# The last two down products of the feed-forward stage by token tile, the last one unsplit

### Which function is being tuned?

```python
h = jnp.square(jax.nn.relu(h1 @ w_up + b_up))        # 256 x 4096
x2 = _layer_norm(ALPHA * h1 + h @ w_down, ln2_g, ln2_b)
# second block
h = rmsnorm(x2, attn_norm)                           # eps 1e-6
proj = jnp.einsum("bsd,de->bse", h, w_in)
```

### What does the change do?

In the code before, the last two down products follow one another: all of chunk 14, then all of chunk 15, both split, the last one by token tile. Now both are made tile by tile: for token tile 0 the split matmuls of chunk 14 and then plain float32 matmuls of chunk 15, which read the squared activations in `ffh` and the down weights in `weight_ring` as they are; then the same for tile 1. The high and low parts of chunk 15 (activations and down weights) are no longer made, and the slot of the ring that holds chunk 15 is free for the next load when the four sums are complete. The layer norm of a tile is made in two passes of 512 columns each, and the sum of squares as well: the first half gives a bias for the root of the second. The diagonal of tile 0 now stands on VectorE between the last add of tile 1 and the statistics of it.

```diff
--- before.py
+++ after.py
@@ -350,6 +350,8 @@
             def chunk_used(at):
 
                 name, i, _ = STREAM[at]
+                if name == "ffn" and i == FF // 256 - 1:
+                    return S["ffn_sums"], 2 * TT
                 if name == "ffn":
                     return S["wdn_split"], 2 * (i + 1)
                 if name == "u":
@@ -648,19 +650,8 @@
                                      lambda h: xs[:, h, k, :], k == 0, k == KT - 1)
                     last.then_inc(S["ffn_up"], 1)
 
-            def ffn_down(it, q, is_first=False, is_last=False):
+            def ffn_down(it, q, is_first=False):
                 pe.wait_ge(S["ffh_split"], it * SLOTS + (q + 1))
-                if is_last:
-
-                    pe.wait_ge(S["wdn_split"], it * (2 * SLOTS) + (2 * q + 2))
-                    for m in range(TT):
-                        for n in range(2):
-                            for k in range(2):
-                                last = three(ps[4 + 2 * m + n][:, :],
-                                             lambda h: ffs[:, q % 2, h, k * SEQ + m * P:k * SEQ + (m + 1) * P],
-                                             lambda h: dns[:, k, h, 512 * n:512 * n + 512], False, k == 1)
-                            last.then_inc(S["ffn_sums"], 1)
-                    return
                 for k in range(2):
                     pe.wait_ge(S["wdn_split"], it * (2 * SLOTS) + (2 * q + k + 1))
                     for m in range(TT):
@@ -669,6 +660,28 @@
                                          lambda h: ffs[:, q % 2, h, k * SEQ + m * P:k * SEQ + (m + 1) * P],
                                          lambda h: dns[:, k, h, 512 * n:512 * n + 512], is_first and k == 0, False)
                 last.then_inc(S["ffn_down"], 1)
+
+            def ffn_last_two_downs():
+
+                q, end = SLOTS - 2, turns * SLOTS
+                whole = ring[:, (CHUNK_AT["ffn", 0] + q + 1) % SLOTS, 2048:4096].rearrange("p (k n) -> p k n", k=2)
+                pe.wait_ge(S["ffh_split"], end - 1)
+                pe.wait_ge(S["wdn_split"], 2 * (end - 1))
+                for m in range(TT):
+                    for n in range(2):
+                        for k in range(2):
+                            three(ps[4 + 2 * m + n][:, :],
+                                  lambda h: ffs[:, q % 2, h, k * SEQ + m * P:k * SEQ + (m + 1) * P],
+                                  lambda h: dns[:, k, h, 512 * n:512 * n + 512], False, False)
+                    if m == 0:
+                        pe.wait_ge(S["ffh_half_ready"], end)
+                        pe.wait_ge(S["ffh_ready"], end)
+                    for n in range(2):
+                        for k in range(2):
+                            last = nc.tensor.matmul(ps[4 + 2 * m + n][:, :],
+                                                    ffh[:, (q + 1) % 2, k * SEQ + m * P:k * SEQ + (m + 1) * P],
+                                                    whole[:, k, 512 * n:512 * n + 512], start=False, stop=(k == 1))
+                        last.then_inc(S["ffn_sums"], 1)
 
             turns = FF // 256 // SLOTS
             ffn_first_up()
@@ -682,10 +695,11 @@
                 for q in range(SLOTS):
                     ffn_up(it, SLOTS + q + 1)
                     ffn_down(it, SLOTS + q)
-            for q in range(SLOTS):
-                if q < SLOTS - 1:
-                    ffn_up(turns - 1, q + 1)
-                ffn_down(turns - 1, q, is_last=q == SLOTS - 1)
+            for q in range(SLOTS - 2):
+                ffn_up(turns - 1, q + 1)
+                ffn_down(turns - 1, q)
+            ffn_up(turns - 1, SLOTS - 1)
+            ffn_last_two_downs()
 
 
             transposed("x2T", "x2_scale", tokA, rdiag)
@@ -1249,8 +1263,9 @@
                     act.wait_ge(S["ffn_up"], it * (2 * SLOTS) + (2 * q + m + 1))
                     A(ffr[:, q % 2, m * SEQ:(m + 1) * SEQ], ps[2 * (q % 2) + m][:, 0:SEQ], ACT.Relu,
                       bias=pcol[:, 0, bass.ds(it * (2 * SLOTS) + (72 + 2 * q + m), 1)]).then_inc(S["relu_ready"], 1)
-                if more:
-                    up_hi(it, q + 1)
+                if not more:
+                    return
+                up_hi(it, q + 1)
                 act.wait_ge(S["ffh_ready"], it * SLOTS + (q + 1))
                 A(ffs[:, q % 2, HI, :], ffh[:, q % 2, :], ACT.Copy).then_inc(S["ffh_hi"], 1)
 
@@ -1270,10 +1285,18 @@
             warm(ACT.Sqrt)
             for m in range(TT):
                 root_of(std[:, m:m + 1], mv3[:, m, 1:2], eps5, 1.0, "h2", m)
-                act.wait_ge(S["row_tile_ready"], m + 1)
-                A(tokB[:, m, :], tokA[:, m, :], ACT.Square, accum_out=ss[:, m:m + 1]).then_inc(S["act_sq"], 1)
+                for n in range(2):
+                    act.wait_ge(S["row_half_ready"], 2 * m + n + 1)
+                    A(tokB[:, m, 512 * n:512 * n + 512], tokA[:, m, 512 * n:512 * n + 512], ACT.Square,
+                      accum_out=ss[:, 2 * m + n:2 * m + n + 1]).then_inc(S["act_sq" if n else "half_sq"], 1)
+                    if n == 0:
+                        act.wait_ge(S["half_sq"], 2 * m + 1)
+                        A(ss[:, 4 + m:5 + m], ss[:, 2 * m:2 * m + 1], ACT.Identity, bias=eps6, scale=1.0 / D)\
+                            .then_inc(S["half_sq"], 1)
+                act.wait_ge(S["half_sq"], 2 * m + 2)
                 act.wait_ge(S["act_sq"], m + 1)
-                A(std[:, 2 + m:3 + m], ss[:, m:m + 1], ACT.Sqrt, bias=eps6, scale=1.0 / D).then_inc(S["x2_std"], 1)
+                A(std[:, 2 + m:3 + m], ss[:, 2 * m + 1:2 * m + 2], ACT.Sqrt, bias=ss[:, 4 + m:5 + m], scale=1.0 / D)\
+                    .then_inc(S["x2_std"], 1)
 
             def normed_T(name, c0, t0=0):
                 for t in range(t0, KT):
@@ -1789,8 +1812,9 @@
                     half = ffr[:, q % 2, m * SEQ:(m + 1) * SEQ]
                     V.tensor_tensor(ffh[:, q % 2, m * SEQ:(m + 1) * SEQ], half, half, ALU.mult)\
                         .then_inc(S["ffh_ready"] if m else S["ffh_half_ready"], 1)
-                if more:
-                    up_lo(it, q + 1)
+                if not more:
+                    return
+                up_lo(it, q + 1)
                 dve.wait_ge(S["ffh_hi"], it * SLOTS + (q + 1))
                 lo(ffs[:, q % 2, LO, :], ffh[:, q % 2, :], ffs[:, q % 2, HI, :]).then_inc(S["ffh_split"], 1)
                 for i in range(2):
@@ -1813,16 +1837,21 @@
                     dve.wait_ge(S["ffn_sums"], 2 * m + n + 1)
                     part = tokA[:, m, 512 * n:512 * n + 512]
                     link(V.tensor_tensor(part, part, ps[4 + 2 * m + n][:], ALU.add))
+                    if m == 1 and n == 1:
+                        diagonal(0)
                     half_stats(m, tokA[:, m, :], P, n)
                 variance(m, P, "h2")
 
             def second_norm(m):
 
                 dve.wait_ge(S["norm_var"], NORM_AT["h2"] + m + 1)
-                link(stt(tokB[:, m, :], tokA[:, m, :], mv3[:, m, 0:1], bcL[:, 0, :], ALU.subtract, ALU.mult))
+                halves = [slice(512 * n, 512 * n + 512) for n in range(2)]
+                for n in halves:
+                    step(stt(tokB[:, m, n], tokA[:, m, n], mv3[:, m, 0:1], bcL[:, 0, n], ALU.subtract, ALU.mult))
                 inverse(m, "h2", m)
-                stt(tokA[:, m, :], tokB[:, m, :], rstd[:, m:m + 1], bcL[:, 1, :], ALU.mult, ALU.add)\
-                    .then_inc(S["row_tile_ready"], 1)
+                for n in halves:
+                    stt(tokA[:, m, n], tokB[:, m, n], rstd[:, m:m + 1], bcL[:, 1, n], ALU.mult, ALU.add)\
+                        .then_inc(S["row_half_ready"], 1)
 
             def diagonal(m):
 
@@ -1832,7 +1861,6 @@
             add_sums(0)
             second_norm(0)
             add_sums(1)
-            diagonal(0)
             second_norm(1)
             diagonal(1)
 
```

### What does the profiler show before the change?

How to read it: one execution, slowest core, us unless ns; L and a number is a source line. 1 busy time by engine, 2 the same in 40 slices (tenths; PEclk the granted TensorE clock), 3 DMA queues, 4 the chain that set the end, 5 groups by cost and what they waited for, 6 DMA issues and landing times.

```text
span 1010.8 us, 12850 instructions
## 1 busy us (share of the span) xinstructions
PE 940.6 (93%) x4986; PEld 648.7 (64%) x4986; DVE 506.0 (50%) x1048; ACT 307.6 (30%) x578; POOL 85.9 (9%) x140
## 2 busy tenths in 40 slices
PE   4999999998994899999969999989978999999996
PEld 3784468867843899999858876764454445444442
DVE  6599998447228555555453445542241333333234
ACT  4412112423011454445333161254142222222212
POOL 5701310000006000000000001000000000000000
PEclk9999999999997899999979999998979999999999
DMA  9622444332333455455422425211148999999971
GB/s 359 250 84 84 176 157 168 113 137 82 127 121 129 136 215 191 167 180 215 187 84 84 165 86 208 84 38 47 61 168 335 416 408 397 398 414 402 411 285 68
DMA packets 22498, 197.98 MB, mean 196 GB/s; under 512 B 2752, under 2 KB 2880, under 8 KB 4656
## 3 DMA queue, kind: packets, MB, share of 16 engines
q1 hardware_dynamic: 16128, 157.45, 40.0%
q0 software_dynamic: 6000, 38.72, 9.7%
q10 hardware_dynamic: 320, 1.11, 0.3%
HBM read 196.22 MB, written 1.05 MB: 195 GB/s over the span
## 4 chain that ended last, share of the span: by engine, by line
PE 72%; DVE 19%; ACT 5%; DMA 2%; issue 1%; ACTq 0%; DVEq 0%
PE bank L441 14%; PE bank L990 11%; PE bank L621 6%; PE bank L622 6%; PE bank L623 6%; PE bank L1014 5%; PE bank L954 4%; PE bank L449 3%; PE bank L808 3%; PE bank L1028 3%; DVE state_region L1646 1%; PE bank L754 1%; DVE split L1769 1%; PE bank L794 1%; DVE state_region L1624 1%; DMA weight_ring<-in_stream 1%
## 5 line engine op out<-in xcount | busy, mean ns | idle before, releaser
L441 PE MATMUL bank<-hT,weight_ring 128*128 128x256 f32 (+1 forms) x768 | 172.8, 387 | 2.8 <-DMA weight_ring<-in_stream 2.8
L441 PEld LDWEIGHTS bank<-hT,weight_ring 128*128 128x128 f32 x768 | 146.9, 192 | 27.7 <-DMA weight_ring<-in_stream 2.9
L621 PE MATMUL bank<-split 128*128 128x256 f32 (+1 forms) x384 | 125.9, 328 | 17.5 <-DVE split L1769 17.5
L622 PE MATMUL bank<-split 128*128 128x256 f32 (+1 forms) x384 | 125.5, 327 | 0.0
L623 PE MATMUL bank<-split 128*128 128x256 f32 (+1 forms) x384 | 125.1, 326 | 0.0
L990 PE MATMUL bank<-weight_ring,gate_region 128*64 128x512 f32 x512 | 114.0, 598 | 0.0
L1769 DVE TENSOR_TENSOR split<-weight_ring,split 128x1024 fp32r<-128x1024 f32 x64 | 77.7, 1256 | 40.9 <-ACT split L1259 33.0
L621 PEld LDWEIGHTS bank<-split 128*128 128x128 f32 x384 | 76.0, 198 | 24.1 <-issue 14.4
L623 PEld LDWEIGHTS bank<-split 128*128 128x128 f32 x384 | 76.0, 198 | 5.2
L622 PEld LDWEIGHTS bank<-split 128*128 128x128 f32 x384 | 76.0, 198 | 5.1
L990 PEld LDWEIGHTS bank<-weight_ring,gate_region 128*64 128x64 f32 x512 | 35.5, 138 | 66.9 <-issue 65.0
(11 more groups left out here) (458 smaller groups left out, 1307.6 us busy)
## 6 DMA issues: line engine op xcount, KB each, us to landing
weight_ring<-in_stream SPq DMA_DIRECT2D x42, 2048.0 KB, 8.0
weight_ring<-in_experts_gu SPq DMA_DIRECT2D x64, 1024.0 KB, 8.3
state_region<-in_experts_dn POOLq DMA_DIRECT2D x32, 1024.0 KB, 7.7
state_region<-in_ln_g POOLq DMA_DIRECT2D x3, 512.0 KB, 5.3
state_region<-in_ln_b POOLq DMA_DIRECT2D x3, 512.0 KB, 6.0
tokA<-in_x ACTq DMA_DIRECT2D x2, 512.0 KB, 4.8
conv_region<-in_b_in POOLq DMA_DIRECT2D x1, 1024.0 KB, 12.3
out<-tokB SPq DMA_DIRECT2D x2, 512.0 KB, 2.7
```

The costliest lines, as they stand in the source:

```text
L441: last = nc.tensor.matmul(o, w[:, k, c0:c0 + P], xT[:, k, n0:n1], start=(k == 0), stop=(k == nk - 1))
L621: nc.tensor.matmul(o, l(HI), r(HI), start=start, stop=False)
L622: nc.tensor.matmul(o, l(HI), r(LO), start=False, stop=False)
```

### How fast was the old version?

| what | value |
|---|---|
| median of 3 runs | 1014.02 us (1011.03 to 1014.18) |
| the profiled execution's own time | 1012.52 us |
| its span | 1010.8 us |
| TensorE matmul busy | 940.6 us, 93% of the span |
| VectorE busy | 506.0 us, 50% |
| ScalarE busy | 307.6 us, 30% |
| chain that ended last, by engine | PE 72%, DVE 19%, ACT 5%, DMA 2% |
| its largest lines in the feed-forward stage (L621, L622, L623) | 6% each |

### Did it help?

Run time went down by 0.72%.

The changed kernel takes 1004.97 us (median of 4 runs, 1004.68 to 1006.46) against 1013.12 us (4 runs, 1011.03 to 1014.18): a ratio of 0.9928, with a 95% interval of 0.9912 to 0.9943, which is 5.8 to 8.9 us of 1013.1. Its profiled execution took 1005.06 us with a span of 1003.4 us, 7.4 us shorter than the span before.

What follows compares the result with a forecast made beforehand. It took the path through TensorE's idle time, the last sum of tile 0 and VectorE's work up to the second diagonal as the bound; 1014.0 - 7.0 = 1007.0 us, range 1004.0 to 1009.6 us.

Steps and rivals of the forecast that it cites:

- the wait and the slow stretch behind it: TensorE before the last down product: 3.6 us idle, then a granted clock of 0.56; the change removes both.
- tile 0 is whole at 6.2 us and tile 1 at 12.4 us: Sums of the last down products: tile 0 whole at 505.6 us, 7.5 us earlier, and tile 1 at 511.8 us.
- a plain float32 product: Unsplit 512-column product of the last chunk on TensorE: two records, 0.87 us, against 0.68 for three split ones.
- almost always busy: VectorE before the change, from the last add of tile 0 at 513.12 us until the second diagonal at 525.31 us.
- the second diagonal: VectorE's diagonal of tile 1, on which TensorE waits: starts at 518.2 instead of 525.31 us, 7.1 us earlier.
- wait 0.4 us for the last sum of tile 1: VectorE has the first half of tile 1 added by 511.4 us, then waits 0.4 us for the last sum.
- the diagonal of tile 0: Moved on VectorE behind the last add of tile 1: about 0.45 us; with add, statistics and variance done at 513.9 us.
- the tail between the end of the norm of tile 1 and its second diagonal: Squaring only the second half there shortens the tail of 1.75 us to about 1.3 us.
- A pass in halves: Normalisation of tile 1 in halves: some 0.1 us more than two passes of 1.28 us, ending at 516.9 us.
- nothing behind is touched: After the second diagonal nothing is changed and weight loads are well ahead, so all the gain reaches the end.
- The way to lose that it named: Clock near half for 15 us behind the diagonal: 15 us lost against 7 gained, 1022 us; slower by over 0.3%: 0.02.
- the base: Time of the kernel before from which the forecast subtracted the gain of 7.0 us: 1014.0 us.

### Why was the prediction right?

The main cause of the gain is that TensorE no longer waits, between the last two down products, for the split of the last down weights into the one buffer that the product before still reads. With this wait alone taken away, by splitting these weights into a place that was free, and the product still split, the order and the norms as before, the kernel took 1006.44 us, a ratio of 0.9931 (0.991 to 0.9952) to the kernel before, against 1004.97 us and 0.9928 (0.9912 to 0.9943) for the whole change. From the end of the last up product to the start of the transposes of token tile 1 it took 20.81 us with that alone, 26.24 us before and 19.43 us after the change, each read from one execution: the wait is 5.43 of the 6.81 us. The other 1.38 us are what the order by token tile wins less what the plain product costs; the times of the whole kernel do not tell the two versions apart.

Point by point, in times from the end of the last up product:

- The prediction said that the wait and the slow stretch behind it (granted clock 0.56) vanish and that tile 0 is whole at 6.2 us and tile 1 at 12.4 us. Measured: 6.19 and 12.39 us. With the idle time of the kernel before filled by matmuls that nobody uses, the clock stayed at 1.00 and the same stretch shrank by 1.58 us, from 26.24 to 24.66 us; so of the 5.43 us that the wait is worth, about 1.6 were the clock behind it and the rest the idle time itself, 3.6 us.
- It said that a plain float32 product costs 0.87 us against 0.68 for the three split ones. Measured: 3.43 us for four, 0.86 us each; three split ones took 0.68 us (0.228 each). The Trainium skill, "FP8 and Floating Point Precision", section "TensorE Precision Notes", says that true FP32 takes four passes through the array. The trace agrees roughly: 0.86 / 0.228 = 3.8 times one fp32r matmul of the same shape.
- It said that before the change VectorE is almost always busy from the last sum of tile 0 to the second diagonal, and that behind the change it would wait 0.4 us for the last sum of tile 1. Measured: 0.22 us. So with the change TensorE sets the time up to the last sum of tile 1, by a small margin, and that margin hangs on tile 0 coming early: with chunk 14 made whole before chunk 15, and all else as changed, VectorE had no such wait, the stretch took 21.82 us, 2.39 more, and the kernel 1007.88 us.
- It gave 0.45 us to the diagonal of tile 0, moved behind the last add of tile 1. From the start of that add to the norm it took 2.08 us (511.56 to 513.64 us), where 1.90 us passed before with the diagonal behind the statistics (518.87 to 520.77 us). No run put this diagonal back alone.
- It put the second diagonal at 518.2 - 499.4 = 18.8 us, 7.1 us earlier than before. Measured: 518.23 - 499.14 = 19.1 us, which is 6.8 us earlier. The term that was mis-sized is the tail between the end of the norm of tile 1 and its second diagonal: 1.3 us was said, 1.64 us measured, against 1.75 before. The square of the second half began 0.3 us after its data were there, behind two short instructions of the first half (0.19 and 0.29 us). A pass in halves costs 0.14 us more than a whole one, but the inverse root is partly hidden behind the first, so that the norm took 2.95 us (513.64 to 516.59 us) against 2.79 before (520.77 to 523.56 us): 0.16 us more, where 0.1 was allowed. What the halves won in the tail they lost in the norm: with norms and squares in whole tiles the stretch took 19.39 us, and the kernel 1005.61 us. The Trainium skill, "VectorE: DVE Perf Modes", section "The TRN2 errata — SBUF-src ops pay a fixed extra latency per instruction", says that VectorE and ScalarE instructions reading SBUF pay a fixed extra latency each. The trace agrees that a part of the time is fixed per instruction: one pass of 1024 columns takes 1.28 us, two of 512 take 1.42 us, and a square of 512 takes 0.62 us where one of 1024 takes 1.06 us.
- It said that nothing behind is touched. Measured: 481.15 us behind the transposes of tile 1, 481.38 before. The way to lose that it named, a clock that stays low for 15 us behind the diagonal, did not happen: directly behind the diagonal only the 3.68 us of the transposes ran at 0.54, about as long as before (3.77 us at 0.52).
- The time, 1004.97 us, lies 2.0 us under the 1007.0 us that were forecast. Of that, 0.9 us is the base, 1014.0 in the sum and 1013.1 us as measured beside the change. The rest is the gain, 8.15 us between the medians where 7.0 was forecast; the spans of the two profiled executions differ by 7.4 us, and all three lie in the interval of 5.8 to 8.9 us.

The parts do not simply add up. In the stretch up to the transposes of tile 1, making chunk 14 whole and then chunk 15 plain costs 1.01 us over the early split, in which the last down weights are split into the free place and all else is as before (21.82 against 20.81 us). Of that, VectorE takes the last sum of tile 0 0.64 us later (at 8.94 against 8.30 us), and it then needs 12.54 against 12.17 us up to the second diagonal, with its norms in halves and the first diagonal moved. The order by tile gives back 2.39, and the whole change is 1.38 us ahead. But the transposes of tile 1 took 3.68 us at a clock of 0.54 with the change and 2.05 us at 1.00 with the early split, so that up to their end it is 23.11 against 22.86 us. In these two executions the clock of the transposes took back what the order by tile won.

### What carries over to other kernels?

When one buffer is used by the last two steps of a stage, look for a place that has just fallen free before restructuring the arithmetic: the single wait was 5.43 of the 6.81 us here. Read a pause of TensorE together with the clock of what follows it, and count from the moment at which the next engine becomes the limit: before the change this was the last sum of the first tile, with the change the last sum of the second, by 0.22 us. Halving instructions of 1 us to overlap two engines pays only if what the overlap saves is more than the fixed part that each new instruction adds to the chain.

### What did the runs show of the hardware?

The same transposes of a tile, 16 records, took between 2.05 us at a granted clock of 1.00 and 3.79 us near 0.5. With the change, tile 0's ran at full clock (2.05 us from 512.82 us), TensorE stood idle for 3.7 us and tile 1's ran at 0.54. But the pauses next to them do not decide it alone.

Timeline of TensorE before, the transposes of the two tiles:

```profile
520.91 3.79 PE L614 MATMUL bank<-state_region,tokA 128*128 128x128 f32 x16 [5.11 <-DVE state_region L1830]
525.65 3.77 PE L614 MATMUL bank<-state_region,tokA 128*128 128x128 f32 x16 [0.96 <-DVE state_region L1830]
```

The same with the early split:

```profile
515.85 3.78 PE L615 MATMUL bank<-state_region,tokA 128*128 128x128 f32 x16 [5.16 <-DVE state_region L1843]
520.59 2.05 PE L615 MATMUL bank<-state_region,tokA 128*128 128x128 f32 x16 [0.96 <-DVE state_region L1843]
```

Both show a pause of 5.1 to 5.2 us, a slow tile 0 and a pause of 0.96 us; then tile 1 is slow in the one and at full clock in the other. What decides it stays open, so the 1.6 to 1.7 us that the early split and the fillers gained in the transposes of tile 1 are not something that either edit was shown to bring, and count as luck.

The profiled execution of the kernel before has a stretch of low clock 234 us behind the transposes, in the expert stage, which that of the kernel with its idle time filled does not have. These are the same 6 us in both. Windows of the kernel before:

```profile
763.42:766.42 3.00, 2.07 (x12) 1.86 (x11) 0.00 (x0) 0.84 (x2) 0.00 (x0) 0.73 1.02 426
766.42:769.42 3.00, 3.00 (x13) 1.23 (x14) 0.00 (x0) 0.84 (x2) 0.00 (x0) 0.70 0.90 374
```

Windows of the run with fillers:

```profile
760.41:763.41 3.00, 2.07 (x15) 1.57 (x16) 0.00 (x0) 1.07 (x3) 0.00 (x0) 1.00 1.02 429
763.41:766.41 3.00, 3.00 (x16) 1.01 (x14) 0.00 (x0) 0.60 (x2) 0.00 (x0) 1.00 0.88 369
```

TensorE was busy for 2.07 of 3.00 us and then for all of 3.00 us in both, yet the clock fell in one only. The work around it took 17.00 us before (757.59 to 774.59 us) and 15.56 us with the fillers (754.52 to 770.08 us), which is 1.44 of the 1.6 us by which the part behind the transposes differs (481.38 against 479.79 us). The changed kernel has the dip too (0.72 and 0.71 in the same place), and so have the profiled executions of the other three variants (0.60 to 0.69 in the lower of the two windows). Whether the fillers removed it or one execution happened to be without it is not shown, for executions of one kernel differ in their clock as well: of the seven of the kernel before that were timed beside the experiments, the four with a mean granted clock of 0.971 took 1011.84 to 1012.88 us and the three with 0.965 or 0.966 took 1013.0 to 1014.33 us; of the four with fillers, two at 0.976 and 0.977 took 1007.94 and 1008.12 us and two at 0.967 took 1008.92 and 1009.02 us. The Trainium skill, "TensorE: Matmul & The Clock Gate", section "What's actually happening", says that the gate's window runs free and does not restart with the kernel; that fits executions of one kernel that differ in their clock, but no run here varied the start alone. So 1 to 2 us between two single executions can be the clock and not the edit.
